# One map of buffers for the raw and the rounded parts of weight tiles, and token tiles by feature, in a decoder block on eight cores

## The chip, the cores and the metric

The kernel runs on 8 cores of one Trainium2 chip (trn2). Each core computes its own 128 of the 1024 token rows and reads all weights for itself; the cores do not exchange anything. The metric is the device time of one execution in microseconds, of the slowest core, as the median of several runs. TensorE is called PE, its weight loads PEld, VectorE DVE, ScalarE ACT and the queue that issues transfers SP.

## The reference

One layer of a hybrid decoder, all in float32, width D = 1024, with 16 learned meta tokens in front of 1024 tokens:

```
u = RMSNorm(h) * norm_mix_g
proj = u @ w_in     # queries, keys, values of attention and of retention, gates
y_da  = RMSNorm per head( (softmax(s1) - lam * softmax(s2)) @ v )   # 8 heads, causal, ALiBi
y_ret = RMSNorm per head( (q k^T * decay) @ v ) * silu(gr)          # 4 heads, causal
h = h + (sigmoid(g_a) * (y_da @ w_proj_da) + sigmoid(g_r) * (y_ret @ w_proj_ret)) @ w_out
h = h + relu(RMSNorm(h) @ w_up)^2 @ w_down                          # hidden width 4096
out = RMSNorm(h)[meta tokens dropped]
```

## The kernel before

**Precision.** A float32 product is made of three matmuls in a rounded format: each operand is a high part (rounded) and a low part (the rest), and hi·hi, lo·hi and hi·lo are summed (lines 554 to 556). For each weight tile, 128 x 1024 words or 512 KB, SP loads `w_raw`, ScalarE rounds it into `w_hi` (line 919), and VectorE computes `w_lo` = raw - hi (line 541), which lies in the place of `w_raw`. TensorE then runs six matmuls of 512 columns over the tile.

**Order.** `PLAN` (function `make_plan`) is a list of 279 steps, and TensorE runs them in that order: K (keys of a head), qr, qa (queries), t (retention's queries times its keys' weights), score (retention's scores), gate (four gates of eight tiles), S and T (attention scores of a head's two maps, and their transposes), retU and retV (retention: probabilities times tokens, one feature tile a step; then times value weights), daU and daV (the same for attention), wr and wd (the projections of both branches), wo, up and down (the MLP, four chunks of eight tiles each way). ydT, mT, uT, fT are transposes of activations. A semaphore counts the steps that TensorE has ended. ScalarE and VectorE also walk through `PLAN`: at each step they first do the roundings that the planner placed there, then wait until TensorE has ended the step, and do what reads its result. Each engine works strictly in its own order, so a rounding that waits holds up all that stands behind it.

**Weights.** `STREAM` lists the 192 tiles in the order of use. SP loads them in this order; each load waits until TensorE has ended the step `behind` it, the last reader of the place. A place (slot) of the kernel before is two tiles wide: raw and low part in one half, high part in the other, both held from the load to the last use. Four slots are always there (`BASE_SLOTS`, at `ring`), and others that open and close with the phases, where other buffers are dead (`places`). `place_tiles` gives each tile the slot that came free first, and chooses from estimated step durations (`step_ns`) at which step ScalarE rounds it (`at`) and at which VectorE computes the low part (`low_at`).

**Tokens.** The eight tiles of all tokens (x) come through the same stream. Tile j holds the 128 tokens of block j, all 1024 features. Blocks 0 to 6 are rounded; block 7 is used raw (`is_plain`). They are loaded among the tiles of gates 2 and 3 (`TOKENS_AFTER`), once the last keys have released their place, and step retU 0 needs all eight. Each retU and daU step reads 128 columns of every tile, so all of them are live until daU 7.

**Tail buffers.** The activations of the projections and the MLP (ydT, merged, mT, h_own, uT, f_st, fT, x_res, g_fin) lie in the place of the token tiles, packed from its start. f_st, relu squared of a chunk, takes VectorE two operations per half: max with 0 from PSUM, then the square.

Of the kernel before, what the change touches and what calls it, by code (L numbers as in the profile page):

```python
# [32 lines left out]
P = 128  # L33
# [98 lines left out]
TOKENS_AFTER = {("gate", 2 + (n + 2) // KT, (n + 2) % KT): (n,) for n in range(BLOCKS)}  # L132
# [30 lines left out]
def is_plain(tile):  # L163

    return tile[0] == "daV" or tile == ("x", LAST_BLOCK)
# [3 lines left out]
def step_ns(s):  # L169

    kind = s[0]
    if " " in kind:
        return 640 * len(last_tiles(*s))
    return {"K": 2610, "stats": 3000, "bcast": 1100, "S": 900, "T": 1100, "retU": 3600, "daU": 6500,
            "daV": 1750, "score": 3600, "qrT": 900, "qaT": 900, "tT": 900, "yrT": 450, "ydT": 450,
            "mT": 450, "uT": 450, "fT": 450}.get(kind, 1280)
# [4 lines left out]
TRANSFER_NS, LATENCY_NS = 1460, 2200  # L181
SPLIT_NS, LOW_NS = 4500, 3000
X_SLACK_NS = 5500

# [5 lines left out]
def place_tiles(opens, closes, whole):  # L190

    slots = [[STEP[s] if s else -1, None] for s in opens]
    ends = [STEP[s] if s else len(PLAN) for s in closes]
    slot, before, behind, at, low_at = {}, {}, {}, {}, {}
    last, queue = 0, 0
    ahead = lambda step, ns: int(np.searchsorted(BEGIN, BEGIN[step] - ns))
    for tile in STREAM:  # L200
        if tile[0] == "x":

            behind[tile] = STEP[("K", DA_HEADS - 1, tile[1] // 2)]
            latest, needed = ahead(STEP[("retU", 0)], SPLIT_NS), ahead(STEP[("retU", 0)], LOW_NS)
# [9 lines left out]
        free = behind[tile]  # L214
        queue = max(queue, BEGIN[free + 1] if free >= 0 else 0) + TRANSFER_NS
        if not is_plain(tile):
            landed = int(np.searchsorted(BEGIN, queue + LATENCY_NS + (X_SLACK_NS if tile[0] == "x" else 0)))
            at[tile] = max(min(landed, latest), free + 1)
            while PLAN[at[tile]][0] in URGENT and at[tile] < latest:
                at[tile] += 1  # L220
            if tile in slot:
                at[tile] = last = max(at[tile], last)
            assert tile not in slot or at[tile] <= FIRST_USE[tile], tile
            low_at[tile] = at[tile]
            while (PLAN[low_at[tile]][0] in URGENT or PLAN[low_at[tile] - 1][0] == "T") and low_at[tile] < needed:
                low_at[tile] += 1
    return slot, before, behind, at, low_at
# [10 lines left out]
    "w_hi": "ScalarE rounded a tile", "lo_dve": "VectorE worked out a tile's rest",  # L238
# [35 lines left out]
    "uT_hi": "ScalarE rounded it, transposed", "uT_lo": "its rest is there",  # L274
    "f_out": "VectorE squared half a chunk of hidden features", "fT_hi": "ScalarE rounded them, transposed",
# [5 lines left out]
def build(nc, t):  # L281
    ctx = ExitStack()
    with ctx:
# [45 lines left out]
        w_at = r_at + 3 * D + P  # L329
# [4 lines left out]
        hi_at, row_at, late_at = r_at + 8448, w_at + 4 * PITCH, w_at + 14528  # L334
# [1167 lines left out]
def weight_stream(x, w_in, w_da, w_ret, w_out, w_up, w_down):  # L1502
# [86 lines left out]
```

## Time and profile before

| | before |
|---|---|
| median of 3 runs | 607.22 us (606.03 to 607.61) |
| profiled execution, its own time | 606.49 us |
| its span, slowest core (core 4) | 604.7 us |
| spans of all cores | 598.4 to 604.7 us |
| TensorE / VectorE / ScalarE busy | 90% / 66% / 52% of the span |
| transferred per core | 110.2 MB, mean 182 GB/s |
| granted TensorE clock, mean of core 4 | 0.969 |

The profile has busy shares of each engine, the granted clock of TensorE, the share of the time in which the core's 16 DMA engines move data, the costliest groups of instructions with the mean duration of one, and for each idle stretch of an engine what ended it. A matmul's row is longer than the distance to the next one, since they are pipelined; the distances are what counts. Stretches are given in us from the start of the span.

### The profile page before, as it was taken

How to read it: one execution, taken by the hardware profiler on the slowest of the kernel's cores; microseconds unless marked ns; L12 is line 12 of the kernel's file. 1: busy time of each engine (PE TensorE's matmuls, PEld its weight loads, DVE VectorE, ACT ScalarE, POOL GpSimd, SP SyncE). 2: the span in 40 equal slices, each digit the busy share in tenths (PEclk: the TensorE clock that was granted, in tenths of full speed). 3: DMA queues.
4: the chain of work that ended last, by engine and by line, in shares of the span. 5: the costliest groups of instructions: out<-in, count | busy, mean ns of one | idle time of the engine just before them, and what ended most of it. 6: DMA issues, size and time to landing. Idle time of an engine off the chain costs nothing.

```text
span 604.7 us, 6953 instructions; the slowest of 8 cores (598.4 to 604.7 us)
## 1 busy us (share of the span) xinstructions
PE 543.5 (90%) x2730; PEld 452.7 (75%) x2730; DVE 398.2 (66%) x528; ACT 316.1 (52%) x408; POOL 0.2 (0%) x4
## 2 busy tenths in 40 slices
PE   1997776999999999996979999999996979999994
PEld 1995554897888987894658888888895657777783
DVE  3997767213647765658898655431128979998995
ACT  4864576103634354427686955221126557866782
POOL 0000000000000000000000000000000000000000
PEclk9997989899899999999899999999998999999999
DMA  7955667104422133059652555222269999999991
GB/s 229 327 179 153 214 182 222 40 1 138 142 105 67 39 105 106 0 163 298 234 201 75 176 188 190 104 70 98 77 211 331 325 314 289 340 336 307 335 338 38
DMA packets 30385, 110.17 MB, mean 182 GB/s; under 512 B 3504, under 2 KB 3760, under 8 KB 30224
## 3 DMA queue, kind: packets, MB, share of 16 engines
q1 hardware_dynamic: 30352, 109.72, 55.3%
q8 instruction: 22, 0.36, 0.3%
q14 instruction: 11, 0.09, 0.1%
HBM read 109.19 MB, written 0.52 MB: 181 GB/s over the span
## 4 chain that ended last, share of the span: by engine, by line
PE 68%; DVE 17%; ACT 6%; DMA 4%; issue 3%; SPq 1%; DVEq 0%; ACTq 0%
PE psum L554 20%; PE psum L555 19%; PE psum L556 19%; DVE w_lo L541 8%; DMA w_raw<-in_w 3%; PE psum L670 2%; PE psum L669 2%; ACT w_hi L919 2%; PE psum L775 2%; DMA xt_raw<-in_xt 2%; PE psum L578 1%; DVE ks L1165 1%; PE psum L676 1%; PE psum L699 1%; ACT ks L919 1%
## 5 line engine op out<-in xcount | busy, mean ns | idle before, releaser
L541 DVE TENSOR_TENSOR w_lo<-w_raw,w_hi 128x1024 fp32r<-128x1024 f32 x176 | 207.7, 1220 | 36.4 <-ACT w_hi L919 35.0
L919 ACT ACTIVATE w_hi<-w_raw 128x1024 fp32r<-128x1024 f32 x176 | 179.0, 1055 | 49.0 <-DMA w_raw<-in_w 48.8
L554 PE MATMUL psum<-xt_hi,w_hi 128*128 128x348 f32 x192 | 63.0, 328 | 12.1 <-DVE xt_lo L1173 12.1
L555 PE MATMUL psum<-xt_lo,w_hi 128*128 128x348 f32 x192 | 62.2, 324 | 0.0
L556 PE MATMUL psum<-xt_hi,w_lo 128*128 128x348 f32 x192 | 62.1, 324 | 0.0
L554 PE MATMUL psum<-w_hi,xo_hi 128*128 128x512 f32 x96 | 43.3, 451 | 13.6 <-DVE w_lo L541 12.4
L554 PEld LDWEIGHTS psum<-xt_hi,w_hi 128*128 128x128 f32 x192 | 36.5, 190 | 13.7 <-issue 12.8
L1246 DVE CUSTOM_DVE_ANT_0 z<-psum,bias 128x1044 f32<-128x1044 f32 x16 | 19.9, 1245 | 31.7 <-PE psum L670 31.7
L555 PE MATMUL psum<-w_lo,xo_hi 128*128 128x512 f32 x96 | 40.0, 417 | 0.0
L556 PE MATMUL psum<-w_hi,xo_lo 128*128 128x512 f32 x96 | 39.9, 416 | 0.0
L1349 DVE TENSOR_SCALAR pud<-psum,vecs 128x512 f32<-128x512 f32 x8 | 6.0, 750 | 49.2 <-PE psum L699 49.2
L919 ACT ACTIVATE pud<-psum,vecs 128x512 f32<-128x512 f32 x8 | 5.5, 689 | 61.5 <-PE psum L699 61.5
L555 PEld LDWEIGHTS psum<-xt_lo,w_hi 128*128 128x128 f32 x192 | 36.5, 190 | 0.0
L556 PEld LDWEIGHTS psum<-xt_hi,w_lo 128*128 128x128 f32 x192 | 36.5, 190 | 0.0
L554 PEld LDWEIGHTS psum<-w_hi,xo_hi 128*128 128x128 f32 x96 | 19.5, 203 | 22.1 <-DVE w_lo L541 15.0
L981 ACT ACTIVATE z<-z,few 128x1044 f32<-128x1044 f32 x16 | 18.7, 1167 | 27.3 <-DVE few L1251 24.9
L554 PE MATMUL psum<-a_hi,x_hi 128*128 128x512 f32 (+2 forms) x88 | 31.7, 360 | 0.0
L556 PE MATMUL psum<-a_hi,x_lo 128*128 128x512 f32 (+2 forms) x88 | 31.3, 355 | 0.0
L555 PE MATMUL psum<-a_lo,x_hi 128*128 128x512 f32 (+2 forms) x88 | 31.2, 355 | 0.0
L919 ACT ACTIVATE a_raw<-psum,few 128x96 f32<-128x96 f32 (+3 forms) x40 | 10.3, 351 | 35.5 <-PE psum L676 35.5
L554 PE MATMUL psum<-w_hi,fT_hi 128*128 128x512 f32 x64 | 25.3, 396 | 2.1 <-DVE w_lo L541 2.1
L554 PE MATMUL psum<-w_hi,uT_hi 128*128 128x512 f32 x64 | 25.6, 400 | 1.8 <-DVE w_lo L541 1.2
(205 smaller groups left out, 1127.7 us busy)
## 6 DMA issues: line engine op xcount, KB each, us to landing
w_raw<-in_w SPq DMA_DIRECT2D x184, 512.0 KB, 7.4
xt_raw<-in_xt SPq DMA_DIRECT2D x8, 522.0 KB, 12.4
x_raw<-in_w SPq DMA_DIRECT2D x8, 512.0 KB, 11.2
decay<-in_decay SPq DMA_DIRECT2D x1, 1504.0 KB, 10.1
bias<-in_dist SPq DMA_DIRECT2D x1, 522.0 KB, 3.9
xo_raw<-in_xo SPq DMA_DIRECT2D x1, 512.0 KB, 17.5
x_res<-in_x_own SPq DMA_DIRECT2D x1, 512.0 KB, 5.9
g_fin<-in_g_fin SPq DMA_DIRECT2D x1, 512.0 KB, 10.8
```

The lines of the kernel that those rows point to most:

```text
L541: return engine.tensor_tensor(lo[:, :], raw[:, :], hi[:, :].bitcast(F32), ALU.subtract)
L554: nc.tensor.matmul(out, st_hi, mv_hi, start=first, stop=False)
L555: nc.tensor.matmul(out, st_hi, mv_lo, start=False, stop=False)
L556: return nc.tensor.matmul(out, st_lo, mv_hi, start=False, stop=last)
L578: mm = nc.tensor.transpose(psum[:, bank, n * P:(n + 1) * P], src, ident[:, :])
L669: nc.tensor.matmul(out, q_hi[:, c, h, :], ks[h % 2][c][:, part], start=True, stop=False)
L670: mm = nc.tensor.matmul(out, q_lo[mine, h, :], ks[h % 2][c][mine, part], start=False, stop=True)
L676: mm = nc.tensor.transpose(psum[:, SCORE_BANKS[j // 4], (j % 4) * P:(j % 4 + 1) * P], z[:, 0, key_cols(j)], ident[:, :])
L775: mm = nc.tensor.matmul(psum[:, 4 + h // 4, (h % 4) * P:(h % 4 + 1) * P], pud[d % 2][:, h, :], w_raw[slot[tile]][:, h * P:(h + 1) * P], st ...
L919: return nc.scalar.activation(dst, src, func, scale=scale)
L981: nc.scalar.activation(z[:, c, 0:LQ], z[:, c, 0:LQ], ACT.Exp, bias=nb[:, c:c + 1], scale=DA_SCALE, accum_out=esum[:, c:c + 1]).then_inc(S[ ...
L1246: nc.vector.tensor_tensor_reduce(z[:, c, 0:LQ].rearrange("p (n k) -> p n k", n=3), psum[:, SCORE_BANKS[0]:SCORE_BANKS[0] + 3, 0:PART], bia ...
```

## The change

**Cells.** The slots are replaced by a list of cells, each one tile wide, with the step that opens it, the step that closes it, and for a few a semaphore to wait for at the first use. The raw tile (and its low part) takes one cell, the high part another, and the planner chooses the second only when it places the rounding: among the cells that are free at that step, the one that came free last. So a loaded tile that is not yet rounded holds one cell instead of two. ScalarE gets a wait for the step that frees the high part's cell. Cells now also lie over the raw transposed tokens while these are dead, over parts of attention's probabilities, and, from daU on, over the token tiles as they end.

**Tokens by feature.** Token tile d now holds feature tile d of all tokens (columns: block, token). Its first seven blocks are rounded, 896 columns, and the last is used raw, in all eight tiles. retU d and daU d read tile d alone. Tiles 0 to 2 are loaded among gates 2 and 3, tile d + 3 behind retV (d, 1) in the stream, and the wait for a token tile stands at each retU d.

**Tail buffers** get fixed units of the token place, in an order in which they die, with the cells closing where they begin. x_res is loaded after (wd half, 0), not after wr 15; g_fin after down 16, not down 0.

**The relu** of f_st moves to ScalarE (PSUM to f_st, `f_relu`), and VectorE does max and product in one operation.

The order of TensorE's steps and its matmuls are the same; the estimates of `step_ns` are new numbers.

```diff
-TOKENS_AFTER = {("gate", 2 + (n + 2) // KT, (n + 2) % KT): (n,) for n in range(BLOCKS)}
+TOKENS_AFTER = {("gate", 2, 6): (0,), ("gate", 3, 3): (1,), ("gate", 3, 7): (2,),
+                **{("retV", d, 1): (d + 3,) for d in range(KT - 3)}}
...
-    return tile[0] == "daV" or tile == ("x", LAST_BLOCK)
+    return tile[0] == "daV"
...
+early_ns = lambda tile: 12000 if tile[0] in ("gate", "retV") else 40000
...
-            n = min((i for i in range(len(slots)) if (i < whole) != is_plain(tile)
-                     and LAST_USE[tile] < ends[i] and slots[i][0] < FIRST_USE[tile]),
-                    key=lambda i: (slots[i][0], i))
-            slot[tile] = n
-            behind[tile], before[tile] = slots[n]
-            slots[n] = [LAST_USE[tile], tile]
...
+            n = min(fits, key=lambda n: (free[n], ends[n], n))
+            fits.remove(n)
+            raw_cell[tile] = n
+            take(tile, n, behind)
...
+        if tile[0] != "x":
+            at[tile] = max(at[tile], min(ahead(FIRST_USE[tile], early_ns(tile)), latest), last)
...
+        if tile[0] != "x":
+            ready = [n for n in fits if free[n] < at[tile]]
+            n = max(ready, key=lambda n: (free[n], -ends[n], -n)) if ready else min(fits, key=lambda n: (free[n], n))
+            at[tile] = last = max(at[tile], free[n] + 1)
+            hi_cell[tile] = n
+            take(tile, n, hi_behind)
...
+        cells = [(ring + D * n, None, None) for n in range(2 * BASE_SLOTS)]
+        cells += [(a_at + D * n, None, ("t", 3, 1)) for n in range(2)]
+        cells += [(a_at + 4 * D, None, ("T", 0)), (a_at + 3 * D, ("t", 3, 1), ("T", 0))]
...
+        cells += [(hi_at + D * n, ("daU", KT - 1), None) for n in range(5)]
+        cells += [(gate_a_at, ("mT", 1), None), (gate_r_at, ("mT", 1), None)]
+        cells += [(x_at + D * n, ("daU", n // 2), closes) for n, closes in enumerate((
+            ("fT", 1, 0), ("fT", 1, 0), ("up", 1, KT - 1), ("fT", 0, 0), ("fT", 0, 0), ("up", 0, KT - 1),
+            ("down", 2 * KT), ("uT", 0), ("uT", 0), ("wd half", 0), ("wr", 2 * KT - 1), ("mT", 0)))]
...
-                act.wait_ge(raw_in[slot[tile]], 16 * turn_of[tile])
-                copy(hi[:, :], raw[:, :]).then_inc(S["w_hi"], 1)
+                    if hi_behind[tile] >= 0:
+                        act.wait_ge(S["pe_step"], hi_behind[tile] + 1)
+                    cell_free(act, tile, hi_cell[tile])
+                    act.wait_ge(raw_in[raw_cell[tile]], 16 * turn_of[tile])
+                copy(hi[:, :], raw[:, 0:hi.shape[-1]]).then_inc(S["w_hi"], 1)
...
             def tokens(j, d):
-                cols = slice(d * P, (d + 1) * P)
-                return x_hi[j][:, cols], x_lo[j][:, cols]
+                rows = slice(j * P, (j + 1) * P)
+                return x_hi[d][:, rows], x_lo[d][:, rows]
...
+                    for half in range(2):
+                        copy(f_st[c % 2][:, halves[half]], psum[:, up_banks(c)[half], :], func=ACT.Relu)\
+                            .then_inc(S["f_relu"], 1)
...
-                        link(nc.vector.tensor_scalar(dst, src, 0.0, None, ALU.max))
-                        nc.vector.tensor_tensor(dst, dst, dst, ALU.mult).then_inc(S["f_out"], 1)
+                        dve.wait_ge(S["f_relu"], 2 * c + half + 1)
+                        nc.vector.scalar_tensor_tensor(dst, src, 0.0, dst, ALU.max, ALU.mult).then_inc(S["f_out"], 1)
...
-            return rows(x, n[0])
+            return x.reshape(BLOCKS, P, KT, P)[:, :, n[0], :].transpose(1, 0, 2).reshape(P, D)
```

## Rows read from the trace of the kernel before

**Rows 1.** The page's busy times: engine, us, share of the span, instructions.

```profile
PE 543.5 (90%) x2730; PEld 452.7 (75%) x2730; DVE 398.2 (66%) x528; ACT 316.1 (52%) x408; POOL 0.2 (0%) x4
```

**Rows 2.** Busy us (x instructions) by stretch, then clock, DMA share, GB/s.

```profile
271.10:315.60 44.50, 34.46 (x127) 23.18 (x127) 38.31 (x54) 34.19 (x49) 0.00 (x0) 0.92 0.77 254
315.60:368.60 53.00, 52.58 (x289) 46.42 (x288) 35.08 (x40) 35.62 (x44) 0.00 (x0) 1.00 0.44 145
368.60:448.30 79.70, 79.70 (x457) 70.17 (x456) 22.94 (x37) 18.05 (x29) 0.00 (x0) 1.00 0.31 110
448.30:470.60 22.30, 17.70 (x88) 13.95 (x86) 17.76 (x30) 15.45 (x18) 0.00 (x0) 0.92 1.00 323
470.60:502.20 31.60, 27.14 (x116) 19.95 (x116) 27.35 (x34) 17.64 (x23) 0.00 (x0) 1.00 0.91 306
502.20:596.60 94.40, 91.10 (x415) 73.93 (x413) 88.04 (x93) 66.63 (x75) 0.00 (x0) 1.00 0.91 305
```

**Rows 3.** Waits of TensorE, whole span: engine, line, releaser, us, times, longest.

```profile
PE psum L554 <- DVE w_lo L541: 22.1, 20, 3.7
```

**Rows 4.** The page's costliest groups: one weight tile on VectorE and ScalarE.

```profile
L541 DVE TENSOR_TENSOR w_lo<-w_raw,w_hi 128x1024 fp32r<-128x1024 f32 x176 | 207.7, 1220 | 36.4 <-ACT w_hi L919 35.0
L919 ACT ACTIVATE w_hi<-w_raw 128x1024 fp32r<-128x1024 f32 x176 | 179.0, 1055 | 49.0 <-DMA w_raw<-in_w 48.8
```

**Rows 5.** Timeline of TensorE in wd, first matmuls of half tiles: start, us.

```profile
472.19 0.39 PE L554 MATMUL psum<-w_hi,ydT_hi 128*128 128x512 f32 x1
...
472.87 0.39 PE L554 MATMUL psum<-w_hi,ydT_hi 128*128 128x512 f32 x1
```

**Rows 6.** Timeline of VectorE behind daV 7.

```profile
456.19 1.28 DVE L1355 TENSOR_TENSOR o_da<-psum,few 128x512 f32<-128x512 f32 x2
...
460.25 1.41 DVE L1272 TENSOR_REDUCE few<-sq_da 128x4 f32<-128x512 f32 x2
```

**Rows 7.** Timeline of TensorE: last daV, ydT's transposes, first up tile.

```profile
449.48 3.73 PE L775 MATMUL psum<-w_raw,pud 128*128 128x128 f32 x32
...
464.89 1.50 PE L578 MATMUL psum<-ident,o_da 128*128 128x128 f32 x7 [2.85 <-DVE o_da L1278]
...
500.62 0.47 PE L554 MATMUL psum<-w_hi,uT_hi 128*128 128x512 f32 x1 [0.61 <-issue]
```

**Rows 8.** Waits of TensorE at 502:597, 448:502, 271:320, 56:103, in this order.

```profile
PE psum L554 <- DVE w_lo L541: 3.3, 3, 1.6
...
PE psum L554 <- DVE mT_lo L1165: 3.0, 2, 1.6
...
PE psum L554 <- DVE w_lo L541: 8.6, 6, 3.7
...
PE psum L554 <- DVE w_lo L541: 7.4, 5, 2.1
```

**Rows 9.** Instructions of w_lo alone, by engine, in the projections.

```profile
448.30:502.20 53.90, 19.96 (x50) 9.65 (x50) 30.41 (x27) 0.97 0.95 313
```

**Rows 10.** Groups f_st and fT_hi at 502:597; one table load of ScalarE.

```profile
L1398 DVE TENSOR_TENSOR f_st<-f_st 128x512 f32<-128x512 f32 x8 | 5.5, 693 | 0.3
...
L919 ACT ACTIVATE fT_hi<-psum 128x512 fp32r<-128x512 f32 x8 | 4.7, 593 | 5.8 <-PE psum L578 5.8
...
332.56 1.28 ACT L919 ACT_TABLE_LOAD   x1
```

**Rows 11.** Timeline of VectorE at the last two heads.

```profile
288.70 1.31 DVE L1261 SCALAR_TENSOR_TENSOR z<-z,few 128x1044 f32<-128x1044 f32 x1
...
312.99 1.31 DVE L1261 SCALAR_TENSOR_TENSOR z<-z,few 128x1044 f32<-128x1044 f32 x1
...
317.84 1.22 DVE L1165 TENSOR_TENSOR xm<-xm_raw,xm 32x1024 fp32r<-32x1024 f32 x1
```

**Rows 12.** Last transpose of t on TensorE; q_hi on ScalarE.

```profile
101.12 1.07 PE L578 MATMUL psum<-ident,t_st 128*128 128x128 f32 x8 [2.19 <-DVE t_lo L1165]
...
143.41 4.84 ACT L919 ACTIVATE q_hi<-psum 64x512 fp32r<-64x512 f32 x8 [33.42 <-PE psum L578]
```

More of the change, by code:

```diff
@@ L198, in place_tiles, with take @@
     last, queue = 0, 0
     ahead = lambda step, ns: int(np.searchsorted(BEGIN, BEGIN[step] - ns))
+    def take(tile, n, freed):
+        freed[tile], free[n] = free[n], LAST_USE[tile]
+        first[tile, n] = not used[n]
+        used[n] = True
     for tile in STREAM:
+        fits = [n for n in range(len(cells)) if tile in LAST_USE and LAST_USE[tile] < ends[n] and free[n] < FIRST_USE[tile]]
         if tile[0] == "x":
             behind[tile] = STEP[("K", DA_HEADS - 1, tile[1] // 2)]
-            latest, needed = ahead(STEP[("retU", 0)], SPLIT_NS), ahead(STEP[("retU", 0)], LOW_NS)
+            latest, needed = ahead(STEP["retU", tile[1]], SPLIT_NS), ahead(STEP["retU", tile[1]], LOW_NS)
@@ L216, in place_tiles @@
[L216 to L226, printed above, removed]
@@ L230 @@
+        low_at[tile] = at[tile]
+        while (PLAN[low_at[tile]][0] in URGENT or PLAN[low_at[tile] - 1][0] == "T") and low_at[tile] < needed:
+            low_at[tile] += 1
+    return raw_cell, hi_cell, behind, hi_behind, first, at, low_at
 SIGNALS = {
@@ L236 @@
     "xm_in": "the meta tokens are in", "res_in": "the core's own tokens are in", "gfin_in": "the last gain is in",
-    "w_hi": "ScalarE rounded a tile", "lo_dve": "VectorE worked out a tile's rest",
+    "w_hi": "ScalarE rounded a tile", "w_lo": "VectorE worked out a tile's rest",
     "xt_hi": "ScalarE rounded transposed tokens", "sq_act": "ScalarE squared a tile of them",
@@ new lines, in build @@
+        cells += [(gate_at + D * n, ("score", BLOCKS), ("gate", n, KT - 1)) for n in range(2)]
+        cells += [(w_at + D * n, ("S", 6, 1), ("S", 7, 1)) for n in range(2)]
+        cells += [(w_at + 4 * PITCH, ("S", 6, 1), ("retU", 0), "k_lo", DA_HEADS),
+                  (hi_at, ("S", 6, 1), ("retU", 1), "k_lo", DA_HEADS),
+                  (hi_at + DA_AT[2], ("T", 7), ("retV", 1, 0)), (hi_at + DA_AT[4], ("S", 7, 1), ("retV", 3, 0)),
+                  (hi_at + DA_AT[8], ("S", 7, 1), ("retV", 5, 0))]
@@ L437, in build @@
-        x_res, g_fin = end("x_res", [D]), end("g_fin", [D])
-        f_st = [end(f"f_st{n}", [D]) for n in range(2)]
-        fT_hi = [end(f"fT_hi{n}", [KT, P], F32R) for n in range(2)]
-        fT_lo = [end(f"fT_lo{n}", [KT, P], F32R) for n in range(2)]
-        out_st = at("out_st", x_at, [D])
-        junk = at("junk", x_at + D, [D])
-        sq_da = at("sq_da", x_at + 3 * D, [DA_HEADS, P])
-        o_da = at("o_da", x_at + 4 * D, [DA_HEADS, P])
-        ret_m = at("ret_m", x_at + 5 * D, [D])
@@ L474, in build, with cell_free @@
         key_cols = lambda j: slice(META + j * P, META + (j + 1) * P) if j < BLOCKS else slice(0, P)
+        def cell_free(eng, tile, n):
+            if first[tile, n] and len(cells[n]) > 3:
+                eng.wait_ge(S[cells[n][3]], cells[n][4])
         @block.sync
@@ L526, in _ @@
                 load(tile)
+            for step, more in others:
+                sp.wait_ge(S["pe_step"], done(*step))
+                more()
             for half in range(2):
```

192 lines of the change are left out of this document (102 added, 90 removed).

## Prediction, made before the changed kernel was run

> **What bounds the kernel now.** I read the busy shares first, then the stages by window, then who ends TensorE's waits, then the timelines of VectorE and ScalarE in the stages that lose time. TensorE is busy for 90% of the span [rows 1], so the share alone says "TensorE". The windows say where that is untrue [rows 2]. From 368.6 to 448.3 us (attention's value sums) TensorE never stops and the DMA engines work at 0.31 of their capacity. From 448.3 to 596.6 us (projections and MLP) the DMA share is 0.91 to 1.00, VectorE is busy 17.8 of 22.3, 27.4 of 31.6 and 88.0 of 94.4 us, and TensorE idles 4.6, 4.5 and 3.3 us. The gates from 271.1 to 315.6 lose 10.0 us of TensorE, again with much DMA (0.77) and VectorE (38.3 of 44.5 us). In all TensorE stands 22.1 us for w_lo [rows 3], and ScalarE 48.8 us for a raw tile before w_hi [rows 4]. One weight tile costs ScalarE 1.06 us (w_hi), VectorE 1.22 us (w_lo) [rows 4] and TensorE 1.36 us (half tiles start 0.68 us apart, [rows 5]); a 512 KB load at the 323 GB/s of the window with a DMA share of 1.00 takes 0.524 MB / 0.323 = 1.62 us [rows 2]. So in a stage of weights alone the loads are slowest, TensorE next, and VectorE is 10% faster than TensorE but has all other work on top.
>
> **The change, part by part.** For each stage I follow the order of work that the new plan gives each engine, with the durations of the rows.
>
> *Projections, 448.3 to 502.2.* Each token tile now holds one feature tile, whose last reader is daU d, so its cells open one by one from daU 0 on; before, all eight were held to daU 7. By the planner's rule, the kernel before had rounded the stream up to wr 8 at the end of daU 7, and asked for tiles up to wr 13. After, it has loaded up to wd 4 and rounded up to wd 2; wd 3 and wd 4 follow before daV 7 ends. This prefetch is hidden: the DMA idles at 0.69 there and VectorE is busy 22.9 of 79.7 us [rows 2]. From the end of daV 7 (453.2, [rows 7]) the chain is: o_da at once, instead of at 456.2 behind two w_lo [rows 6]; the squares and w_hi, w_lo of wd 5, which the plan keeps ahead of the norms, to 457.4; the norms, 3.9 us from 460.25 [rows 6] to the first product now; that product, 0.7. The transposes stand at 462.0 against 464.9 [rows 7]. TensorE has only 6.8 us of work (wr 9 to 13), to 460.0, so it still waits 2 us. VectorE then has four w_lo (4.6 us) before the two ydT_lo, as now, so wd 0 starts at 468.0; no weight of wd is late any more, and its first half ends at 475.5. Then merged (1.4), four w_lo (three now) and mT_lo: wo 0 waits 2.7 us instead of 1.6 [rows 8]. Before the second mT_lo lie three w_lo instead of five, and that wait of 1.4 us [rows 8] goes. With h_own 0.7, two w_lo and uT_lo 1.1 as now, up (0, 0) starts at 494.9 instead of 500.6 [rows 7]: gain 5.7. What is late next is VectorE: 24 roundings instead of 27 [rows 9], and 12 us of small work, in 48 us.
>
> *The MLP, 502.2 to 596.6.* Three waits for w_lo cost 3.3 us [rows 8] and about 0.3 us each to restart. They lie behind the bursts of VectorE: f_st is 0.69 + 0.69 us a half [rows 10]. After, roundings run five to eight tiles (over 6.8 us) ahead of use, and each burst is 0.69 us a half shorter. Gain 4.3. Loads: after daU 7 there remain 75 weight tiles, x_res and g_fin, 77 x 1.62 = 125 us, so the last lands at 573. Its rounding comes five tiles before the end, near 578: the loads stop being the bound, with 5 us to spare. ScalarE takes over the clipping: nearest row, fT_hi from PSUM at 0.59 us a half [rows 10], eight halves, 4.7 us, in a window where ScalarE is busy 66.6 of 94.4 us [rows 2]. I cost it at nothing; with that cover gone it is 4.7. No row shows whether Relu needs a function table loaded; a load is 1.28 us [rows 10], once, also hidden. The Trainium skill (ScalarE: Activation LUTs, Rules for kernel authors) says to put relu on VectorE and not on ScalarE, which speaks against this edit; rows of this size say the reverse, 0.59 us against 0.69. By that rule the edit would lose, and the sum would be 4.7 us worse at most.
>
> *Gates and the last two heads, 271.1 to 315.6.* Now eight token tiles (seven rounded) are loaded and rounded among the gates; after, two, and the rest one by one in the retention loop, where the DMA share is 0.44 and VectorE busy 35.1 of 53 us [rows 2]. That takes five x_lo of 1.2 us off VectorE, so at best 6 us come back. By the order of work less does. The raw tile of gate (2, 6) has no token tiles ahead of it any more and lands near 274, and the longest wait, 3.7 us [rows 8], goes. But its w_lo sits ahead of the second logits of head 6 and waits for ScalarE's exponential and w_hi, so those logits stay at 281. Then the sum of the maps of head 6 starts at 286.6 instead of 288.7, that of head 7 at 309.0 instead of 313.0, and xm_lo ends at 316.2 instead of 319.1 [rows 11]. retU 0 waits for that last one: gain 2.9 us. In the retention loop the tightest place is retU 3, where ScalarE has 7.6 us of gate functions (with two table loads as in [rows 10]) plus a w_hi that now waits for retV (1, 1): by my count pur_lo comes 13.0 us after retU 2, against a need at 13.0. I cost it at nothing, and 0 to 4 us if it slips.
>
> *Start to the scores, 0 to 102.2.* 17 tiles now need no step of TensorE before they load (7 before). The waits for w_lo are 7.4 us there [rows 8]. But ScalarE still stands for lambda's sums, and the copies of keys, q_a and t lie in the same order, so the t rows are bound by ScalarE: followed through, the last transpose of t starts at 99.2 instead of 101.1 [rows 12]. Gain 1.9; bounds 0 (that chain alone counts) and 7.4 (every such wait goes).
>
> *A loss at 143.* Two w_hi (2.1 us) now lie between the last score and q_hi, because their cells open only with that step. The first attention scores wait for q_hi [rows 12] and q_lo: 1.1 to 2.1 us. I take 1.1, as they partly run while TensorE does gate tiles.
>
> *Unchanged:* the matmuls, the number of w_lo, the final chain, the columns of x rounded (7 x 1024 against 8 x 896), the bytes.
>
> **Sum.** 1.9 - 1.1 + 2.9 + 5.7 + 4.3 = 13.7 us off the span of 604.7. The profiled execution took 606.5 with what lies around the span, so 592.8; the median of the runs is 0.7 above that execution. I forecast 593.
>
> **The rivals.**
> (a) *All waits for weights go.* VectorE's order of work is no bound, as w_lo runs ahead everywhere. Then the 22.1 us [rows 3] and the 3.0 for mT_lo [rows 8] go, less 1.1: 607 - 24 = 583. For it: five to eight tiles of lead. Against: VectorE busy 38.3 of 44.5 us.
> (b) *VectorE stays the bound.* Prefetch buys its three fewer roundings and the MLP's waits: 3 x 1.22 + 4.3 = 8 us, 599. For it: VectorE's busy shares of 0.8 to 0.93 after 448 [rows 2].
> (c) *Slower: ScalarE's queue waits on TensorE.* Each w_hi now waits for the last reader of its cell, often the step just before it, and all behind it on ScalarE (pur_hi, exponentials, transposed copies) waits too. From a step's end to the next w_lo is 1.06 + 1.22 + 0.1 = 2.4 us. It decides where the lead falls under two tiles (2.7 us), above all in the retention loop, rounds of 6.5 us with pur_hi behind the w_hi: if seven rounds lose 3 us each, 21 - 14 = 7 us slower, 614.
> (d) *Nothing that counts:* losses as in (c), but of 2 us a round, eat the gain: 607.
> That the change doesn't do what it says can't be: the cells are fixed by the program.
>
> **How the numbers follow.** Forecast 0.50, (a) 0.22, (b) 0.13, (c) 0.08, (d) 0.07. A difference under 0.3% (1.8 us) can't be told from none. Faster: 0.50 + 0.22 + 0.13 and 0.02 of (d), 0.87; same 0.05; slower 0.08. The range reaches to (a) and past (b): 583 to 602. Within it lie the bounds of the early stage (0 to 7.4), of retU 3 (0 to 4) and of the clipping (0 to 4.7).
>
> **What would show it.** DMA share over 0.5 from 368.6 to 448.3; o_da right behind daV 7; no wait of TensorE for w_lo after up (0, 0); a last load that lands over 10 us before the end of the matmuls; mT's first wait still there. At the gates: the maps of head 7 some 4 us earlier, VectorE still busy above 0.8. At 143: q_hi 2 us behind the transposes. Wrong would be: waits for pur_lo in front of TensorE in the retention, a table load before f_st, or w_hi waiting for loads after 500.

## The result, and the profile after

| | before | after |
|---|---|---|
| median | 606.72 us (606.03 to 607.61, 4 runs) | 600.00 us (599.81 to 600.22, 4 runs) |
| ratio | | 0.9887 (95%: 0.987 to 0.9904) |
| span of the slowest core | 604.7 us (core 4) | 598.3 us (core 1) |
| spans of the other cores | 598.4 to 604.2 us | 592.8 to 595.5 us |

The kernel became 6.7 us faster. The forecast was 593, a gain of 13.7: right in sign, and 600 lies in the range, but the gain is half of what was forecast. The spans say already where to look: the forecast's sum gives a span of 591.0; seven cores end at 592.8 to 595.5, and one at 598.3. The kernel's time is that of the slowest.

One note on the runs: in four of the comparisons below, most cores of every kernel, the kernel before too, had a granted clock of 0.81 from about 20 to 185 us, and some near the end; where that leaves no ratio, I read the stages, core by core.

The page of the kernel after, of its slowest core: busy times, and the groups that answer to [rows 4].

```profile
PE 549.1 (92%) x2730; PEld 460.2 (77%) x2730; DVE 394.3 (66%) x521; ACT 321.0 (54%) x417; POOL 0.2 (0%) x4
...
L571 DVE TENSOR_TENSOR w_lo<-w_raw,w_hi 128x1024 fp32r<-128x1024 f32 x176 | 209.1, 1221 | 49.0 <-ACT w_hi L945 46.5
L945 ACT ACTIVATE w_hi<-w_raw 128x1024 fp32r<-128x1024 f32 x176 | 179.9, 1054 | 86.4 <-PE psum L585 75.7
```

ScalarE no longer stands for a raw tile (48.8 us before) but for the last reader of a cell, 75.7 us. The loads have stopped being what it waits for. Core 4, the slowest before, by the same stretches as [rows 2]: gates, retention, value sums, two halves of the projections, MLP.

```profile
265.20:306.50 41.30, 35.12 (x147) 25.38 (x146) 30.90 (x45) 23.69 (x37) 0.00 (x0) 0.95 0.71 233
306.50:360.10 53.60, 52.85 (x290) 46.85 (x289) 41.78 (x50) 43.26 (x55) 0.00 (x0) 0.98 0.55 180
360.10:440.50 80.40, 80.40 (x457) 70.83 (x456) 36.53 (x48) 28.63 (x39) 0.00 (x0) 1.00 0.56 175
440.50:459.50 19.00, 17.06 (x99) 14.61 (x98) 11.27 (x23) 9.36 (x12) 0.00 (x0) 0.99 0.77 252
459.50:494.00 34.50, 30.79 (x125) 23.82 (x124) 31.31 (x37) 19.96 (x24) 0.00 (x0) 0.91 1.00 337
494.00:590.00 96.00, 91.25 (x417) 74.80 (x415) 78.26 (x92) 66.31 (x79) 0.00 (x0) 0.99 0.77 253
```

The value sums now carry the prefetch (DMA share 0.56, 0.31 before), and the MLP is relieved (0.77, 0.91 before; VectorE 78.3 us, 88.0 before). Waits of TensorE over the whole span of that core, as in [rows 3, 8]:

```profile
PE psum L583 <- DVE w_lo L571: 16.0, 9, 3.0
...
PE psum L583 <- DVE mT_lo L1202: 2.8, 1, 2.8
...
PE psum L607 <- DVE o_da L1315: 1.9, 1, 1.9
PE psum L698 <- issue: 1.9, 1, 1.9
```

The waits for w_lo fell from 22.1 to 16.0 us (13.0 on core 1). None is left in the MLP, but 10.7 us are between 36 and 104 us, where there were 7.4 [rows 8]. The last line is the wait for q_lo before the first attention scores. It was 0.9 us before, and it is the key to the rest.

**Where the time went, by stage.** A stage here runs from the end of one step of TensorE to the end of another, from the trace of every core. (The expectations call the projections' stage "wr 9 to the last wo step"; it is counted from the end of daU 7.) The middle columns are medians of the eight cores (lowest to highest). The right ones set the slowest core after against the slowest before, since these two make the result.

| stage | before | after | core 1 after less core 4 before | forecast |
|---|---|---|---|---|
| start to last transposes of t, and scores | 142.6 | 142.1 | -2.1 | -1.9 |
| seven gate tiles around S (0, 0), S (0, 1) | 15.1 (15.1 to 16.5) | 18.2 (16.2 to 21.9) | +5.4 | +1.1 |
| heads to T 5 | 111.2 | 111.3 | +0.1 | 0 |
| last two heads and gates, retention, value sums | 176.5 | 173.3 | -2.9 | -2.9 |
| wr 8 (end of daU 7) to last wo step | 51.4 | 48.1 | -3.6 | -5.7 |
| MLP | 96.7 | 93.2 | -3.4 | -4.3 |
| sum | | | -6.5 | -13.7 |

Two stages carry 6.4 of the missing 7.2 us: the one behind 142 us (4.3) and the projections (2.1). The timeline of ScalarE (core 4) in the first, which answers to [rows 12]:

```profile
141.31 2.01 ACT L945 ACTIVATE w_hi<-w_raw 128x1024 fp32r<-128x1024 f32 x2 [32.58 <-PE psum L585]
143.22 4.82 ACT L945 ACTIVATE q_hi<-psum 64x512 fp32r<-64x512 f32 x8
```

Two w_hi stand ahead of q_hi as forecast, and TensorE's wait grows by 1.0 us, as forecast. What wasn't forecast comes behind it. TensorE on core 1 (the wait, then the scores), at its first four score matmuls and two of the gate tile behind them:

```profile
148.74 0.40 PE L698 MATMUL psum<-ks,q_hi 128*128 128x348 f32 x1 [1.93 <-issue]
149.07 0.42 PE L699 MATMUL psum<-ks,q_lo 64*128 64x348 f32 x1
149.42 0.66 PE L698 MATMUL psum<-ks,q_hi 128*128 128x348 f32 x1
150.01 0.65 PE L699 MATMUL psum<-ks,q_lo 64*128 64x348 f32 x1
...
152.79 0.63 PE L585 MATMUL psum<-w_hi,xo_lo 128*128 128x512 f32 x1
153.21 0.63 PE L583 MATMUL psum<-w_hi,xo_hi 128*128 128x512 f32 x1
```

and the same steps on core 0, in the same execution:

```profile
149.49 0.40 PE L698 MATMUL psum<-ks,q_hi 128*128 128x348 f32 x1 [1.95 <-issue]
149.81 0.42 PE L699 MATMUL psum<-ks,q_lo 64*128 64x348 f32 x1
150.16 0.42 PE L698 MATMUL psum<-ks,q_hi 128*128 128x348 f32 x1
150.52 0.43 PE L699 MATMUL psum<-ks,q_lo 64*128 64x348 f32 x1
...
152.15 0.39 PE L585 MATMUL psum<-w_hi,xo_lo 128*128 128x512 f32 x1
152.38 0.39 PE L583 MATMUL psum<-w_hi,xo_hi 128*128 128x512 f32 x1
```

The waits are equal (1.93 and 1.95 us). Core 0 goes on at 0.35 us from one score matmul to the next and 0.23 for 512 columns; core 1 at 0.59 and 0.42. The stretches say why: busy, then granted clock (third figure from the end), of core 1 and of core 4.

```profile
150.00:160.00 10.00, 10.00 (x21) 6.20 (x21) 3.85 (x7) 1.77 (x3) 0.00 (x0) 0.50 0.58 186
160.00:170.00 10.00, 10.00 (x52) 9.26 (x52) 5.92 (x8) 4.86 (x7) 0.00 (x0) 0.85 0.15 52
```

```profile
150.00:160.00 10.00, 10.00 (x32) 6.70 (x33) 5.03 (x11) 2.85 (x6) 0.00 (x0) 0.83 0.69 225
160.00:170.00 10.00, 10.00 (x65) 10.00 (x64) 5.56 (x6) 3.85 (x5) 0.00 (x0) 1.00 0.11 42
```

Core 1 runs ten whole us at 0.50, which is the lower of the two levels, 1.2 GHz, right behind the wait; core 4 a third of that. The whole stretch at 0.50 on core 1 is

```profile
149.40:163.00 13.60, 13.60 (x29) 8.81 (x29) 6.60 (x13) 2.52 (x4) 0.00 (x0) 0.50 0.55 177
```

PE is "busy" all through on both, so a busy share doesn't show it. The wait was 1.93 to 1.95 us on all eight cores. Cores 0, 2 and 6 had nothing at 0.50 behind it and took 16.2 us for the stage, core 4 had 3.4 us of it and took 17.5, cores 3, 5 and 7 had 6.8 and took 18.9, core 1 took 21.9: some 0.4 us more for each us at 0.50. Before, behind a wait of 0.9 us, only core 4 fell to it, for 3.4 us (16.5 us; the others 15.1). The Trainium skill (TensorE: Matmul & The Clock Gate, Wait — 56ns, not 53.3ns?) gives 215.7 and 426.7 ns from start to start for 512 columns at the two levels; the rows have 0.23 and 0.42 to 0.43.

**Theory 1:** a wait of TensorE costs its length and the lower clock that may follow it, by an amount that differs from core to core; with eight cores the worst draw counts. **Theory 2:** only the lengths count, and the shortfall lies in the order of work. **Theory 3**, added later: the lower clock is a fixed sum, and filling one wait only moves it to the next.

### The profile page after: what moved, and what is told of

Read it like the earlier page. It is cut to its first block, busy times and chain, and to the rows that moved or that the text cites. A ratio compares the mean times of both kernels' runs of the same rounds, so it can differ in the third digit from the quotient of the medians.

```text
span 598.3 us, 7140 instructions; the slowest of 8 cores (592.8 to 598.3 us)
## 1 busy us (share of the span) xinstructions
PE 549.1 (92%) x2730; PEld 460.2 (77%) x2730; DVE 394.3 (66%) x521; ACT 321.0 (54%) x417; POOL 0.2 (0%) x4
## 4 chain that ended last, share of the span: by engine, by line
PE 78%; DVE 12%; issue 4%; ACT 3%; DMA 2%; SPq 0%; DVEq 0%; ACTq 0%
PE psum L583 22%; PE psum L584 22%; PE psum L585 22%; DVE w_lo L571 4%; PE psum L699 3%; PE psum L698 3%; PE psum L801 2%; PE psum L607 2%; DMA xt_raw<-in_xt 2%; PE psum L705 1%; DVE ks L1202 1%; ACT w_hi L945 1%; PE psum L723 1%; DVE z L1283 1%; PE psum L719 0%
## 5 line engine op out<-in xcount | busy, mean ns | idle before, releaser
L571 DVE TENSOR_TENSOR w_lo<-w_raw,w_hi 128x1024 fp32r<-128x1024 f32 x176 | 209.1, 1221 | 49.0 <-ACT w_hi L945 46.5
L945 ACT ACTIVATE w_hi<-w_raw 128x1024 fp32r<-128x1024 f32 x176 | 179.9, 1054 | 86.4 <-PE psum L585 75.7
L1283 DVE CUSTOM_DVE_ANT_0 z<-psum,bias 128x1044 f32<-128x1044 f32 x16 | 19.9, 1245 | 35.2 <-PE psum L699 35.2
L584 PE MATMUL psum<-w_lo,xo_hi 128*128 128x512 f32 x96 | 41.9, 436 | 0.0
L585 PE MATMUL psum<-w_hi,xo_lo 128*128 128x512 f32 x96 | 41.6, 433 | 0.0
L583 PE MATMUL psum<-t_hi,xt_hi 128*128 128x256 f32 (+4 forms) x72 | 24.2, 335 | 2.1 <-DVE t_lo L1202 2.1
## 6 DMA issues: line engine op xcount, KB each, us to landing
x_res<-in_x_own SPq DMA_DIRECT2D x1, 512.0 KB, 15.1
```

The lines of the kernel that those rows point to most:

```text
L571: return engine.tensor_tensor(lo[:, :], raw[:, 0:lo.shape[-1]], hi[:, :].bitcast(F32), ALU.subtract)
L583: nc.tensor.matmul(out, st_hi, mv_hi, start=first, stop=False)
L584: nc.tensor.matmul(out, st_hi, mv_lo, start=False, stop=False)
L585: return nc.tensor.matmul(out, st_lo, mv_hi, start=False, stop=last)
L945: return nc.scalar.activation(dst, src, func, scale=scale)
L1283: nc.vector.tensor_tensor_reduce(z[:, c, 0:LQ].rearrange("p (n k) -> p n k", n=3), psum[:, SCORE_BANKS[0]:SCORE_BANKS[0] + 3, 0:PART], bia ...
```

## The experiments

**The order at q_hi, a filled wait, the two other edits.** The first four kernels ran together; before was 617.93 us there. The kernel after didn't run beside them, so their ratios can't be set against its own, and the stages say more.

```
e1  -URGENT = ("S", "T")
    +URGENT = ("S", "T", "qaT")
e2   pe.wait_ge(S["p_out"], 9)
    +for _ in range(12): nc.tensor.matmul(psum[:, SCORE_BANKS[0], 0:PART], xt_hi[0][:, 0:P], xt_hi[0][:, 0:PART], ...)
     pe.wait_ge(S["qT_lo"], 2)
e3  -ScalarE: copy(f_st, psum, func=ACT.Relu);  VectorE: scalar_tensor_tensor(f_st, psum, 0.0, f_st, max, mult)
    +VectorE: tensor_scalar(f_st, psum, 0.0, None, max); tensor_tensor(f_st, f_st, f_st, mult)
e4  -cells += [(x_at + D * n, ("daU", n // 2), closes) for n, closes ...
    +cells += [(x_at + D * n, ("daU", KT - 1), closes) for n, closes ...
```

> The changed kernel, but no rounding is placed at the step qaT: the two w_hi (and w_lo) of gate (0, 5) and (0, 6) come one step later, behind q_hi. Theory 1 (a wait of TensorE costs more than its length, because the granted clock is at its lower level behind it, and the slowest core sets the time): the first attention scores wait about 1 us less, no core stays at the lower clock as long as from 150 to 163 us, and the time falls by 3 to 5 us, to 595 to 597. Theory 2 (the wait costs its length, and what is missing lies elsewhere): 599. If nothing hangs on that order: 600.

Measured: 609.91 us, ratio 0.9851 (0.9804 to 0.9899). The wait before S (0, 0) went back to 0.9 us, but the stage took 19.0 to 20.6 us (16.2 to 21.9 in the kernel after): a new wait of 2.1 us stood before S (0, 1), for the first logits, which VectorE now did behind later roundings. The order was moved, not the loss.

> The changed kernel with twelve extra matmuls (348 columns, result not used) on TensorE in front of its wait for q_lo, so that it works while it would wait. The wait itself is unchanged, at 1.9 us. Theory 1 (the clock): the stretch from 150 to 160 us shows a granted clock near 1.0 instead of 0.5 to 0.83 and the time falls by 3 to 5 us, to 595 to 597. Theory 2 (the wait's length is all that counts): 600 or a little more, and the clock does not matter to the sum.

Measured: 607.58 us, 0.9835 (0.9806 to 0.9863). The stage takes 17.9 us on all eight cores, within 0.01 us, at a granted clock of 0.81 and never 0.50; e3 beside it, without the extra matmuls, has 16.2 to 20.6, and 3.4 to 10.2 us at 0.50 on seven of its eight cores. Core 3 of e2, then core 5 of e3, ten us from the first scores on:

```profile
157.00:167.00 10.00, 10.00 (x36) 6.92 (x35) 5.17 (x8) 2.88 (x4) 0.00 (x0) 0.81 0.73 234
```

```profile
156.00:166.00 10.00, 10.00 (x21) 6.32 (x22) 3.47 (x7) 2.46 (x4) 0.00 (x0) 0.50 0.50 183
```

What went is the lower level, and the spread with it. That is theory 1's sign. The extra matmuls aren't free: three cores of the kernel after in a later comparison (c2), at 0.81 and without a stretch at 0.50, took 17.0 us for the stage, 0.9 less.

> The changed kernel with one part undone: VectorE clips and squares f_st in two operations, ScalarE does neither. If roundings run far enough ahead, as the forecast had it, VectorE has room: no wait of TensorE for w_lo in the MLP, and 600 as before. If the edit itself removed the three waits (3.3 us and their restarts), they come back: 603 to 604. If ScalarE's queue suffered from the edit: 598.

Measured: 609.67 us, no ratio; the MLP takes 93.2 us with clipping on either engine. On VectorE the two operations are 684 and 693 ns a half tile (e3), on ScalarE Relu is 596 (the kernel after). The Trainium skill's rule (ScalarE: Activation LUTs, Rules for kernel authors) to keep relu on VectorE, whose figure is for bf16, isn't borne out by these float32 durations, nor does following it cost anything here: the edit is worth nothing by itself.

> The changed kernel, but the cells over the token tiles all open at daU 7, as the places there did before, instead of one by one. Forecast's mechanism (prefetch during the value sums feeds the projections): the DMA share from daU 0 to daU 7 falls towards 0.3, the projections wait for loads again, and 3 to 6 us come back: 603 to 606. Rival (VectorE is the bound there and the prefetch buys nothing, the gain came from the separate cells): 600.

Measured: 626.70 us, slower than before, though without a ratio (623.6 and 627.0 us where the clocks compare, against 616.7 to 618.9). The stretch from wr 8 to the last wo step takes 66 us (48.1 in the kernel after). The wait of TensorE and the instruction behind it on VectorE:

```profile
PE psum L607 <- DVE h_own L1418: 16.2, 1, 16.2
```

```profile
504.84 0.69 DVE L1418 TENSOR_TENSOR h_own<-psum,x_res 128x512 f32<-128x512 f32 x1 [16.58 <-DMA x_res<-in_x_own]
```

This run misses its expectation, both in the time (603 to 606) and in its mechanism. The DMA share in the value sums fell to 0.51, at 140 GB/s (0.56 and 175 in the kernel after; towards 0.3 was expected), and from the end of daV 6 to the end of (wo half, 0) the cores took 41.4 us in the median, as in the kernel after (41.5), without a wait for w_lo. All of the 18 us lies behind that step, 16.2 of it in the wait for one transfer, x_res, that got behind the late weight loads in SP's queue. So the cells that open one by one keep that load from coming late; that they feed the projections' own weights, as the forecast had it, isn't shown.

**The tail, lambda, and a longer wait in the kernel before.** The next four ran together; before was 607.96 us.

> The changed kernel itself, unedited, as the yardstick for the kernels that run beside it. Both theories: 0.989 of the kernel before, some 7 us less, as in its first runs; undisturbed cores at 593 to 594 us, the slowest at 597 to 598. If the first attention scores are where the slowest core loses its time (theory 1), the stage of the seven gate tiles around them (16.2 to 21.9 us in the first execution) is again the one in which the cores differ most.

Measured: 600.37 us, 0.9873 (0.9851 to 0.9895); the stage 17.5 to 21.9 us, and the core with 21.9 is again the slowest (598.6; the others to 594.5). It is core 4 this time, core 1 the first.

```
b1  (kernel before) -for m in range(2):                 four copies of q_hi and a signal each
                    +for n_copy, m in enumerate((0, 0, 1)):   the first four made twice
```

> The kernel before, with the first four copies of q_hi made twice, so that the wait of TensorE before the first attention scores grows from 0.9 us by 2.4 us, to 3.3 us; nothing else is changed. Theory 2 (length alone): the stage of the seven gate tiles around it goes from 15.1 to 17.5 us on every core, the time rises by 2.4 us, ratio 1.004. Theory 1 (clock behind the wait too): the stage goes to 18 to 22 us, by another amount from core to core, with a granted clock at its lower level for some of the 10 us behind the wait, and the slowest core ends 4 to 7 us later: 1.007 to 1.012.

Measured: 615.15 us (before 607.96), ratio **1.0094 (1.0061 to 1.0126)**. Core 7, wait and stretches:

```profile
PE psum L669 <- issue: 3.4, 1, 3.4
```

```profile
150.00:160.00 10.00, 7.21 (x14) 4.15 (x14) 5.47 (x8) 5.32 (x8) 0.00 (x0) 0.57 0.34 119
160.00:170.00 10.00, 10.00 (x40) 7.96 (x40) 6.19 (x11) 5.50 (x8) 0.00 (x0) 0.75 0.49 156
```

The wait grew by 2.4 us. The stage grew from 15.1 to 19.0 us on five cores and to 22.7 or 22.8 on three: 3.9 and 7.6 us. The kernel lost 0.94% or 5.7 us for a wait 2.4 us longer. Theory 2 had 1.004, outside the interval. This is the change's kind of loss, made in the kernel before by a wait longer than the change's own (3.4 us; 1.9 there).

```
e5  +eight matmuls of 512 columns before pe.wait_ge(S["y_da"], 1)     (ydT 0)
    +eleven of them before pe.wait_ge(S["mT_lo"], 1)                  (wo 0)
```

> The changed kernel, with matmuls whose results nobody reads put into two waits of TensorE: eight of 512 columns before the wait for the normed heads (ydT) and eleven before the first wait for mT_lo (wo 0). The waits keep their length; TensorE only has something to do in them. Theory 1 (the lower clock behind a wait is part of its price): the steps behind the two waits, 1.9 to 2.6 us each in the changed kernel (wr 14, wr 15, wd 0, wo 1), take 1.4, and the stretch from wr 9 to the last wo step goes from 48.1 to 45.5-46.5 us: 2 us faster than the changed kernel. Theory 2 (only the length of a wait counts): the stretch stays at 48 us or grows by the part of the extra matmuls that sticks out, 0 to 1 us slower.

Measured: 0.9833 (0.9801 to 0.9865), 597.5 and 598.0 us in the two runs with undisturbed clocks. wr 8 to the last wo step takes 46.7 us (48.1), just short of theory 1's 45.5 to 46.5: 1.4 us, not 2. Theory 1 holds at one of the two waits alone. wr 14 and wr 15 took 1.38 us each with the matmuls in front of them, but wd 0 ends where it did, 16.2 us behind daV 7, since it now waits for ydT_lo. The gain is all at the second wait: (wo 0) and (wo 1) together 5.8 us instead of 7.1.

```
e8  -step ("qa", 3):  ScalarE waits for "lam", Exp;  VectorE lambdas()
    +both ahead of the loop over the steps
```

> The changed kernel, with lambda's sums on VectorE and their exponential on ScalarE moved from between the tiles of q_a (step qa 3) to before the loop over the steps, where both engines stand idle. It tests why the earlier loads gave nothing before 102 us: ScalarE stands there from 68 to 75 us for those sums, with the raw tiles of t long in. If that order is what holds the t tiles (my reading), their w_lo come up to 5 us earlier, the 6.5 us that TensorE waits for w_lo between 36 and 102 us fall to 2 to 4, and the first score starts 2 to 4 us earlier, all of which stays to the end: 0.983 to 0.986 of the kernel before. If instead the rounding of the keys (ks and its rest on VectorE) holds them, the first score starts within 1 us of now and the time is that of the changed kernel.

Measured: 598.96 us, 0.981 (0.9769 to 0.9852). On core 4 the waits for w_lo between 36 and 104 us are

```profile
PE psum L583 <- DVE w_lo L571: 5.7, 4, 2.9
```

(7.7 us for the kernel after beside it), and the stages up to the last transposes of t take 2.0 us less (98.5 against 100.5; the t steps alone 22.9 against 25.8, medians). The waits fell less than expected (2 to 4 us), the time a little more (0.983 to 0.986). So before 102 us the loads were not the bound, and the order of the engines' work was.

**One more gate tile as cover.**

```
e10 -plan += [("qaT",)] + gate[1:5]   ...  if h == 0: plan += gate[1:3]
    +plan += [("qaT",)] + gate[1:6]   ...  if h == 0: plan += gate[1:2]
```

> The changed kernel, with five gate tiles instead of four between the transposes of q_a and the first attention scores (and one fewer behind them). TensorE gets 1.4 us more work before it needs q_lo, and the plan then keeps one w_hi ahead of q_hi instead of two (1.0 us). Nothing else is moved and the work is the same. The wait of 1.9 us should be gone. By the length of the wait alone (theory 2) that is worth 1.9 us: 0.984 of the kernel before. By theory 1 (what the clock does behind the wait is the larger part, and by another amount on each core) the stage of the seven gate tiles falls from 16.2-21.9 us to 14.5-15.5 on all eight cores, the cores end within 2 us of each other instead of 5, and the slowest core gains 5 us: 0.977 to 0.981.

Measured: 599.83 us, 0.9876 (0.9791 to 0.996); before 606.83. Half right. On four cores there was no wait at all, and the stage took 13.9 us. On the other four it took 17.2 to 19.9, with a new wait before S (0, 1). The wait and the timeline of VectorE on core 3:

```profile
PE psum L698 <- DVE few L1283: 3.5, 1, 3.5
```

```profile
149.75 1.22 DVE L571 TENSOR_TENSOR w_lo<-w_raw,w_hi 128x1024 fp32r<-128x1024 f32 x1 [1.91 <-ACT w_hi L945]
152.78 1.23 DVE L571 TENSOR_TENSOR w_lo<-w_raw,w_hi 128x1024 fp32r<-128x1024 f32 x1 [1.80 <-ACT w_hi L945]
154.03 1.25 DVE L1283 CUSTOM_DVE_ANT_0 z<-psum,bias 128x1044 f32<-128x1044 f32 x1
```

The logits stand behind two w_lo whose raw tiles were asked for at 141.0 and 141.5 us, at the head of nine loads that SP issued within 8 us; these come at another time on each core.

> Three edits to the changed kernel together: the fifth gate tile before the first attention scores, lambda's sums ahead of the loop over the steps, and eight matmuls of 512 columns whose results nobody reads in the wait before ydT. If the three costs lie at three places and are independent, they add up: 5 us (the first scores) + 2.5 (the t tiles) + 1.5 (wr 14, wr 15, wd 0) = 9 us less than the changed kernel, near 591 us, 0.972 to 0.976 of the kernel before. If a core that loses no clock at one place loses it at the next (theory 3: the lower clock is a fixed sum that only moves), the slowest core still loses some 5 us somewhere else, and the time stays at 595 to 597 us, 0.981.

Measured (e10, e8's edit and the matmuls before ydT): 595.92 us, 0.9803 (0.9734 to 0.9872), theory 3's number, but not for its reason. Two things ate the sum. The wait for the logits was still there on four cores (18.2 to 18.5 us). And the projections took 48.2 us as in the kernel after: with only the first wait filled, wr 14 and wr 15 took 1.38 us each, and (wo 0) and (wo 1) together 7.1 to 7.4 us on six cores, against 5.8 with both filled (e5). The expectation of e15 reads this as a loss that moved to the next wait. It had been there all along: in the kernel after, with neither filled, they take 7.0 to 7.4 us on seven of eight cores. The clock of the kernel after (core 4) and of e11 (core 2) there:

```profile
479.70:483.10 3.40, 3.40 (x12) 2.62 (x11) 2.23 (x2) 1.47 (x2) 0.00 (x0) 0.50 0.97 347
```

```profile
479.00:483.00 4.00, 4.00 (x15) 3.08 (x14) 2.49 (x3) 1.55 (x2) 0.00 (x0) 0.58 0.99 332
```

What the matmuls before ydT save on wr 14 and wr 15 is waited for in front of wd 0 (core 2 of e11; 0.2 us on core 4 of the kernel after):

```profile
PE psum L584 <- DVE ydT_lo L1212: 1.7, 1, 1.7
```

```
e13 (on e10)  K 2: its w_hi behind S (0, 0);   gate (0, 7): its w_lo behind S (0, 0)
```

> The kernel with the fifth gate tile before the first scores, and its new wait taken up: there, on four of eight cores, the first logits stood on VectorE behind w_lo of gate (0, 7) and K 2, whose raw tiles had been asked for only at the last score (141 us) and came 9 to 12 us later. Here the first logits stand ahead of both, and w_hi of K 2 behind the first exponential. If this queue order made the wait of TensorE before the second scores (2.3 to 3.5 us), that wait is gone on all cores, the stage of the seven gate tiles is 13.9 to 15.5 us everywhere (13.9 to 19.9 before this edit), and the slowest core gains 4 to 5 us on the changed kernel: 0.979 to 0.982 of the kernel before. If it was the load of the distances itself, which VectorE needs for the logits and which is asked for at the same moment, the wait stays and the time is that of the last run, 0.9876.

> The same, with lambda's sums ahead of the loop over the steps and the eight extra matmuls before ydT. If the costs lie at separate places: 4 to 5 us for the first scores, 2.5 for the t tiles, 1.5 behind ydT, together 8 to 9 us less than the changed kernel, near 591 us, 0.973 to 0.976 of the kernel before, and below the 0.9803 of the three edits without the new order. If the loss only moves on (theory 3), 0.980 again.

Measured: 619.15 and 614.06 us beside 627.64 for before, all with the lowered clock, no ratio. The stage took 13.9 us on the four cores at the full clock and 15.8 on the twelve others, and no core waited over 0.2 us: the order on VectorE was the cause of the new wait, the load of the distances wasn't. Core 3 of e13 had in its place

```profile
140.00:150.00 10.00, 10.00 (x40) 6.97 (x39) 5.30 (x8) 5.61 (x10) 0.00 (x0) 1.00 1.01 384
150.00:160.00 10.00, 9.82 (x55) 8.89 (x56) 7.52 (x12) 6.29 (x8) 0.00 (x0) 1.00 0.15 48
```

a granted clock of 1.00 throughout.

**What it brings the whole kernel.** Two comparisons more.

> The changed kernel itself again, as the yardstick of this comparison: 0.987 to 0.989 of the kernel before, the stage of the seven gate tiles at 16.2 to 21.9 us by core.

> The kernel with the fifth gate tile before the first scores and the first logits ahead of the two w_lo, once more. It is known from the cores at the full clock that its stage takes 13.9 us; what is open is what that brings the whole kernel. If the first scores are where the slowest core lost 4 to 5 us against my sum (theory 1), they come back: 0.978 to 0.982 of the kernel before, 5 us less than the changed kernel beside it. If only the length of the wait counts there (theory 2): 2 us less, 0.984.

> The same, with lambda's sums ahead of the loop over the steps (2.5 us on the t tiles) and extra matmuls in both waits of the projections, eight before ydT and eleven before wo 0. With those before ydT alone, wr 14, wr 15 and wd 0 kept the full clock, but wo 0 and wo 1 took 7.1 to 7.4 us instead of 5.8: the loss had moved to the next wait. With both filled, the stretch from wr 9 to the last wo step should take 46.6 us as in the run with both (48.1 in the changed kernel). Sum: 5 + 2.5 + 1.5 = 9 us less than the changed kernel, near 591 us, 0.972 to 0.976. If the lower clock moves on further down the kernel whatever is filled, 0.979 to 0.982.

> The changed kernel itself, as the yardstick: 600 us, 0.987 to 0.989 of the kernel before, if no clock is lowered throughout as in the comparison before this one.

> The kernel with the fifth gate tile before the first scores and the first logits ahead of the two w_lo. The comparison before gave it 0.9811 under a clock that was lowered from 60 to 195 us on most cores, and no ratio for the changed kernel beside it. At the full clock: theory 1 (the slowest core gets its 5 us back) 595 us, 0.978 to 0.982; theory 2 (the 2 us of the wait) 598 us, 0.985.

> The five edits together. At the full clock 591 us or a little less, 0.970 to 0.975 of the kernel before, if each loss was a loss at its own place; 0.979 to 0.982 if the lower clock only moves on.

| kernel | first comparison (before 618.58) | second (before 627.55) |
|---|---|---|
| after | 619.58, no ratio | 621.82, no ratio |
| e13's order again (e16, e18) | 606.91, 0.9811 (0.9771 to 0.9851) | 618.48, no ratio |
| five edits (e15, e19) | 599.71, **0.9694 (0.9675 to 0.9713)** | 600.46, no ratio |

The first row of orders favours theory 1 (0.978 to 0.982) over theory 2 (0.984 to 0.985), but the interval touches both, and the kernel after has no ratio beside it; what the order brings the whole kernel at the full clock stays open. The five edits (e13's order, lambda early, both waits of the projections filled) are the best version I ran, and beat both kernels: their ratio is 1.9% below the change's own, under a clock that was lowered for most cores. (Beside them, the one run of the kernel after that can be compared took 607.79 us, which makes it 1.3%.) The projections took 46.6 us, as with both waits filled alone, and the first scores 13.9 or 15.8 us, so nothing in these runs supports theory 3. I expected 0.972 to 0.976; that it is less I can't divide up, since before's own time was disturbed there too.

## Why the prediction was half right

- **The step that failed: "A loss at 143 ... 1.1 to 2.1 us. I take 1.1".** The wait was priced by its length. The length was right (1.9 us instead of 0.9), its price wasn't: the stage grew by 1.1 us on three cores, 2.4 to 3.9 on four and by 6.9 on core 1, in step with the time at 0.50, and the slowest core against the slowest was +5.4. The granted clock of 0.50 behind the wait, equal waits on two cores with different matmul distances, and the 5.7 us that 2.4 us more wait cost in the kernel before show it. The gain that was forecast for this core was thus reduced by 4.3 us.
- **Projections, forecast 5.7, came to 3.6.** The chain was right in its lengths: counted from the end of daV 7 on core 4, the transposes start at 8.7 us (forecast 8.8), the first half of wd ends at 22.5 (22.3), wo 0 waits 2.8 (2.7), o_da starts at once. The steps behind the waits were not: wr 14 took 2.45 us instead of 1.36, wo 1 2.56. The first cost nothing, as wd 0 was bound by ydT_lo and ended on time. The second is 1.4 us of the term: the wait in front of it grew from 1.6 to 2.8 us, as forecast, and behind the longer one seven of eight cores ran more slowly, none before. Filled, it gives that back (e5); 0.7 us of the term stay unexplained. That the early cells bring the rest by prefetch, as forecast, e4 doesn't show. The matmuls of wr 14 and of wd 0, start and duration:

```profile
460.15 0.63 PE L583 MATMUL psum<-w_hi,yrT_hi 128*128 128x512 f32 x1
460.58 0.63 PE L584 MATMUL psum<-w_lo,yrT_hi 128*128 128x512 f32 x1
...
464.53 0.40 PE L583 MATMUL psum<-w_hi,ydT_hi 128*128 128x512 f32 x1
464.77 0.39 PE L584 MATMUL psum<-w_lo,ydT_hi 128*128 128x512 f32 x1
```

- **MLP, forecast 4.3, came to 3.4.** The three waits for w_lo are gone, and the last load lands by 570 us (DMA share 0.01 from 570 to 580), 15 us before the last matmul. The clipping cost nothing, as I had it; no table load stands before it. What was forecast above the measured waits of 3.3 us (0.3 us each to restart) isn't there.
- **Gates and retention, forecast 2.9, came to 2.9** as the sum of -3.1 before the retention and +0.2 behind. The sums of the maps on VectorE answer to [rows 11]: 2.4, 4.9 and 3.6 us earlier by the clock of the trace, of which 0.1 lies before this stage.

```profile
286.35 1.31 DVE L1298 SCALAR_TENSOR_TENSOR z<-z,few 128x1044 f32<-128x1044 f32 x1
...
308.12 1.31 DVE L1298 SCALAR_TENSOR_TENSOR z<-z,few 128x1044 f32<-128x1044 f32 x1
...
314.24 1.22 DVE L1202 TENSOR_TENSOR xm<-xm_raw,xm 32x1024 fp32r<-32x1024 f32 x1
```

  VectorE isn't above 0.8 busy there, as I had said, but at 30.9 of 41.3 us. No wait for pur_lo appeared.
- **Start to the scores, forecast 1.9, came to 2.1 on the pair that counts,** but not by what I had named: the t steps themselves gained nothing (24.4 to 25.8 us before, 24.9 to 28.0 after), and waits for w_lo rose to 10.7 us on core 4. The seeming gain is in the steps around them, which differ by as much from core to core (start to t: 99.9 to 103.8 us). The lower bound, 0, was the truth, and lambda's sums were the reason (e8).
- **The rivals.** The time fell on (b)'s 599, for another reason than (b)'s: VectorE is no bound in the MLP now. (c) wasn't seen: ScalarE waits 75.7 us for TensorE, and the retention loop grew by 0.5 us in the median, 1.2 on one core. Its idea, a w_hi that holds up what stands behind it on ScalarE, was true in the one place where I had counted it, and there it cost most.

## What to carry to other kernels

Price a wait of TensorE at its length only if the stage keeps its clock: behind 1.9 to 3.4 us of waiting, granted clock and matmul distances fell for anything from 0 to 13.7 us, on a core that differed from run to run, and with eight cores the worst one sets the time. So look at the spread of a stage over the cores before its median, remove a short wait rather than lengthen it (one more tile of other work ahead, and urgent work first in each engine's queue), and where it can't go, put work whose result nobody reads into it. Ask first what the steps behind the wait are bound by: where another engine's result holds them anyway (wd 0), the filled wait buys nothing. And when a load comes earlier, ask which instruction the rounding stands behind: from 36 to 102 us more lead in the loads gave nothing until lambda's sums were moved.

## What the runs showed of the hardware that I had not expected

- Two cores of one execution with equal waits of 1.93 and 1.95 us went on at different clocks: the stage behind took 21.9 us on one and 16.2 on the other. What decides which core goes on at the lower one, and for how long, stays open here. Over two executions of the kernel after, 16 cores, its values come in steps, 16.2, 17.5, 18.9, 21.9 us, with 0, 3.4, 6.8 and 13.7 us of it at 0.50.
- A wait made 2.4 us longer cost 3.9 us on five cores (3.4 us at 0.50) and 7.6 us on three (13.7 us), and nothing between.
- With extra matmuls in the wait the stage took 17.9 us on all eight cores, within 0.01.
- Two raw tiles asked for at 141 us, at the head of nine loads, came at other times on each core, so that VectorE had both worked out at 150.5 us on one and at 154.0 on another (e10); an order of work that held on four cores failed on the other four of the same execution.
